# A 2,048-token encoder layer on eight cores: another order of work up to the first block, part of the softmax sums on TensorE, and other layouts of x and output in HBM

### What does this kernel compute?

```python
n1 = rmsnorm(x, g_mix)                                   # (16, 2048, 1024)
q, k, v, u, gates = split(n1 @ w_in)                     # 512, 128, 128, 512, 2048 wide
q, k = rope(rmsnorm(q)), rope(rmsnorm(k))                # 8 query heads, 2 key heads, 64 wide
a = softmax(q k^T / 8) v @ w_attn_up                     # all 2048 keys, both directions
p = (pool(u) @ pool_w * pool_scale) @ w_pool_up          # centred means over 2, 4, 8, 16 tokens
h = x + (sigmoid(g_a) * a + sigmoid(g_p) * p) @ w_out
h = h + cross_attention(rmsnorm(h), rmsnorm(mem))        # 256 memory tokens, 4 heads, 256 wide
h = h + relu(rmsnorm(h) @ w_ff1)**2 @ w_ff2              # 4096 wide
out = rmsnorm(h, g_final)
```

### What was edited?

The first pass of sequence 0 becomes one function, `startup`. It normalises the eight pieces as before, with four x buffers in place of three (the fourth in `U`), and between them issues keys, values, the four query chunks of tokens 0 to 511, the sixteen `u` tiles and the first seven steps of the attention generator. It has two rope buffers for the tables. The rest of that attention runs in the background of the memory stage and of the first gates of block 0, whose order changes to gates 0, 1, 2, then the end of the attention, then ups 0 and 1. In chunks 1 to 3 of that attention, every second exponential tile is summed over keys by TensorE with a matrix of ones, into a PSUM bank; the others stay with VectorE. Of the sixteen copies of `u` from PSUM twelve go to ScalarE. `v_stage` takes its bank from the other rotation. x, mem, the rope tables and the output lie in HBM so that a partition's part of a transfer is contiguous (x pieces: 8 KB in place of 1 KB).

```diff
-    xT = nc.dram_tensor("xT", [2, 1024, 2048], F32, kind="ExternalInput").ap()
-    memT = nc.dram_tensor("memT", [2, 1024, 256], F32, kind="ExternalInput").ap()
+    xH = nc.dram_tensor("xH", [2, 8, 128, 2048], F32, kind="ExternalInput").ap()
+    xB = nc.dram_tensor("xB", [2, 4, 128, 4096], F32, kind="ExternalInput").ap()
+    memB = nc.dram_tensor("memB", [2, 128, 2048], F32, kind="ExternalInput").ap()
...
-    rope_d = nc.dram_tensor("rope", [2, 128, 2048], F32, kind="ExternalInput").ap()
+    rope_d = nc.dram_tensor("rope", [4, 128, 1024], F32, kind="ExternalInput").ap()
...
-    outT = nc.dram_tensor("outT", [2, 1024, 2048], F32, kind="ExternalOutput").ap()
+    outB = nc.dram_tensor("outB", [2, 4, 128, 4096], F32, kind="ExternalOutput").ap()
...
+        RS = dict(t=(Fb[:, 0, :], Fb[:, 1, :], Fb[:, 2, :]), tk=(("Fb", 0), ("Fb", 1), ("Fb", 2)),
+                  sq=PT[:, 0, 0, :], sqk=("PT", 0), cs=cs[:], csk=["cs"], q="cs")
+
+        def rope_mm(wcol, wkey, w, tb, b, R=RS):
             for kc in range(8):
                 mm(ps[:, b, :], w[:, wcol + kc * 128: wcol + (kc + 1) * 128], n1[:, kc, tb * 512:tb * 512 + 512],
                    kc == 0, kc == 7, [wkey] + n1k(tb, kc), [PS(b)])
-            act(PT[:, 0, 0, :], ps[:, b, :], AF.Square, [PS(b)], [("PT", 0)])
-
-        def rope_rest(b, b2, gcol, gscol, dst, dstkey):
-            t0, t1, rt = Fb[:, 0, :], Fb[:, 1, :], Fb[:, 2, :]
-            k0, k1, kr = ("Fb", 0), ("Fb", 1), ("Fb", 2)
-            mm(ps[:, b2, :], bd_bf[:], PT[:, 0, 0, :], True, True, [("PT", 0), "bd"], [PS(b2)])
+            act(R["sq"], ps[:, b, :], AF.Square, [PS(b)], [R["sqk"]])
+            S.live.add(b)
...
+        def load_rope(tb, R=RS):
+            S.dma("sp", lambda e: e.dma_start(out=R["cs"], in_=rope_d[tb].rearrange("p (a t) -> p a t", t=512)),
+                  R["q"], writes=R["csk"])
...
+        XB0 = [(h[:, 0:4, :].rearrange("p a (b n) -> p (a b) n", n=256), [[("h", k)] for k in range(4)], "xh0"),
+               (h[:, 4:8, :].rearrange("p a (b n) -> p (a b) n", n=256), [[("h", k)] for k in range(4, 8)], "xh1"),
+               (xs[:], XSK, "xs"),
+               (U[:, 0:8, :].bitcast(F32).rearrange("p a (b n) -> p (a b) n", n=256),
+                [[("U", k), ("U", k + 1)] for k in range(0, 8, 2)], "xu")]
...
-            b = gbank()
+            b = mbank()
...
+        def startup(at):
+            F = [Fm[:, k, :] for k in range(3)]
+            cs2 = U[:, 12:16, :].bitcast(F32)
+            RA = dict(t=F, tk=[("F", k) for k in range(3)], sq=U[:, 8, :], sqk=("U", 8), cs=cs[:], csk=["cs"], q="cs")
+            RB = dict(RA, cs=cs2.rearrange("p (a b) n -> p a (b n)", a=2), csk=[("U", k) for k in range(12, 16)], q="cs2")
+            load_half(0, 0, XB0)
+            load_bg(P_KV)
+            load_half(0, 1, XB0)
+            load_piece()
+            load_rope(0, RA)
+            load_half(0, 2, XB0)
+            load_half(0, 3, XB0)
+            load_piece()
+            load_rope(1, RB)
+            w_q, wk_q = piece(P_Q)
+            w_u, wk_u = piece(P_U)
+            nu = [0]
+            hold = {}
+            def u(n):
+                for _ in range(n):
+                    kt = nu[0]
+                    nu[0] += 1
+                    u_tile(kt, w_u, wk_u, mbank(), "act" if kt % 4 else "dve")
+            def k_mm(tb):
+                hold["b"] = mbank()
+                rope_mm(0, "wbg", wbg, tb, hold["b"], RA)
+            def k_rope(tb):
+                rope_rest(hold["b"], mbank(), C_GK, C_GKS, kT[:, tb * 512:tb * 512 + 512], ("kT", tb), RB if tb % 2 else RA)
+            def q_mm(ch):
+                hold["b"] = mbank()
+                rope_mm(ch * 1024, wk_q, w_q, 0, hold["b"], RA)
+            def q_rope(ch):
+                rope_rest(hold["b"], mbank(), C_GQ, C_GQS, qb[:, ch, :], ("q", ch), RA)
+            ts(nbg[:], vec[:, C_BG:C_BG + 16], -1.0, ALU.mult, ["vec"], ["nbg"])
             sq256(*XB0[0][0:2], 6)
-            yield
             for i in range(8):
-                x, xk, _ = XB0[i % 3]
-                stat256(gbank(), i % 2, 6)
+                x, xk, _ = XB0[i % 4]
+                stat256(mbank(), i % 2, 6)
                 if i + 1 < 8:
-                    sq256(*XB0[(i + 1) % 3][0:2], 6)
-                kb = kv_mm(i // 2 - 1) if i % 2 == 0 and i > 0 else None
-                apply256(x, xk, C_GMIX, i % 2, n1_out(i), 6)
-                if i + 3 < 8:
-                    load_half(s, i + 3, XB0)
-                if kb is not None:
-                    kv_rest(i // 2 - 1, kb)
-                    load_rope(i // 2)
-                yield
-            kb = kv_mm(3)
-            kv_rest(3, kb)
+                    sq256(*XB0[(i + 1) % 4][0:2], 6)
+                def rows(i=i, x=x, xk=xk):
+                    apply256(x, xk, C_GMIX, i % 2, n1_out(i), 6)
+                    if i + 4 < 8:
+                        load_half(0, i + 4, XB0)
+                if i in (0, 1):
+                    rows()
+                elif i in (2, 4, 6):
+                    tb = i // 2 - 1
+                    k_mm(tb)
+                    v_stage(tb)
+                    k_rope(tb)
+                    rows()
+                    if i == 4:
+                        load_rope(3, RB)
+                        load_piece()
+                        next(at)
+                        u(2)
+                        next(at)
+                    if i == 6:
+                        S.dma("pool", lambda e: e.dma_start(out=ident[:], in_=ident_d), "constc", writes=["ident"])
+                        S.dma("pool", lambda e: e.dma_start(out=band[:], in_=band_d.rearrange("p (a n) -> p a n", n=144)),
+                              "constc", writes=["band"])
+                        S.dma("pool", lambda e: e.dma_start(out=poolw[:], in_=poolw_d.rearrange("p (g d) -> p g d", d=128)),
+                              "constc", writes=["poolw"])
+                        u(2)
+                        next(at)
+                        u(1)
+                elif i == 3:
+                    q_mm(0)
+                    u(1)
+                    q_rope(0)
+                    rows()
+                    q_mm(1)
+                    u(1)
+                    q_rope(1)
+                elif i == 5:
+                    q_mm(2)
+                    u(1)
+                    q_rope(2)
+                    rows()
+                    next(at)
+                    q_mm(3)
+                    release()
+                    u(1)
+                    q_rope(3)
+                    load_rope(2, RA)
+                    next(at)
+                elif i == 7:
+                    u(1)
+                    rows()
+                    mem_load(0)
+                    next(at)
+                    u(2)
+                    load_piece()
+            k_mm(3)
+            v_stage(3)
+            load_bg(P_Q)
+            u(1)
+            k_rope(3)
+            u(2)
+            next(at)
+            u(16 - nu[0])
+            release()
...
+        def attn_gen(c, pe_sum=()):
...
+                if n // 8 in pe_sum:
+                    if k0 == 0:
+                        sbank[0] = mbank()
+                    for e_ in range(2):
+                        mm(ps[e_ * 64:(e_ + 1) * 64, sbank[0], :], ones_bf[:, 0:64], PT[:, r + 1, e_, :], k0 == 0, False,
+                           ["ones", ("PT", r + 1)], [PS(sbank[0])])
+                    if k0 == 0:
+                        copy("dve", acc, PT[:, r, :, :], [("PT", r)], ak)
+                    elif k0 < 14:
+                        tt("dve", acc, acc, PT[:, r, :, :], ALU.add, ak + [("PT", r)], ak)
+                    else:
+                        tt("dve", accb, acc, PT[:, r, :, :], ALU.add, ak + [("PT", r)], [rk])
+                elif k0 == 0:
...
+                b = sbank[0] if ch in pe_sum else mbank()
                 for e_ in range(2):
-                    mm(ps[e_ * 64:(e_ + 1) * 64, b, :], ones_bf[:, 0:64], accb[:, e_, :], True, True, ["ones", rk], [PS(b)])
+                    mm(ps[e_ * 64:(e_ + 1) * 64, b, :], ones_bf[:, 0:64], accb[:, e_, :], ch not in pe_sum, True,
+                       ["ones", rk], [PS(b)])
...
-            src = xT[s].rearrange("(kc p) t -> p kc t", p=128)[:, :, tb * 512:tb * 512 + 512]
+            src = xB[s, tb].rearrange("p (kc t) -> p kc t", t=512)
...
+            if hook is not None:
+                gates(1)
+                gates(2)
+                hook()
+                ups(0)
+                ups(1)
+            for j in range(1 if hook is None else 3, 8):
...
+            dst = outB[s, tb].rearrange("p (kc t) -> p kc t", t=512)
...
-        for n, _ in enumerate(p1_first(0)):
-            if n == 0:
-                ts(nbg[:], vec[:, C_BG:C_BG + 16], -1.0, ALU.mult, ["vec"], ["nbg"])
-            if n in (3, 5, 7, 8):
-                load_piece()
-        S.dma("pool", lambda e: e.dma_start(out=ident[:], in_=ident_d), "constc", writes=["ident"])
```

(112 more changed lines are left out.)

### Where does the old version spend its time?

How to read it: one execution, slowest core, us unless ns; L and a number is a source line. 1 busy time by engine, 2 the same in 40 slices (tenths; PEclk the granted TensorE clock), 3 DMA queues, 4 the chain that set the end, 5 groups by cost and what they waited for, 6 DMA issues and landing times.

```text
span 2610.5 us, 36959 instructions; the slowest of 8 cores (2603.0 to 2610.5 us)
## 1 busy us (share of the span) xinstructions
PE 2303.7 (88%) x11720; PEld 959.4 (37%) x11720; DVE 1467.9 (56%) x1977; ACT 1319.3 (51%) x1931; POOL 592.7 (23%) x478
## 2 busy tenths in 40 slices
PE   4688879997999979987999897999899997998797
PEld 2233333333334333443333433333333333333343
DVE  4585665566565665535487456555645565553423
ACT  4466554375544654454465365447554465445321
POOL 3101214230232213211231120322113120312031
PEclk8788989998999999999999999999999998999899
DMA  7517979962335524364325341335223441336142
GB/s 193 107 29 162 199 176 214 229 202 82 98 129 151 156 74 138 114 184 138 121 98 129 109 152 60 124 118 165 97 97 114 146 152 51 127 113 193 65 146 97
DMA packets 81771, 342.75 MB, mean 131 GB/s; under 512 B 5936, under 2 KB 24496, under 8 KB 54576
## 3 DMA queue, kind: packets, MB, share of 16 engines
q1 hardware_dynamic: 74672, 295.75, 34.4%
q0 software_dynamic: 6912, 44.65, 11.2%
HBM read 338.89 MB, written 46.14 MB: 147 GB/s over the span
## 4 chain that ended last, share of the span: by engine, by line
PE 68%; DVE 11%; DMA 7%; issue 6%; ACT 6%; POOL 1%; DVEq 0%; ACTq 0%; SPq 0%; POOLq 0%
PE ps L274 67%; DVE Fb L291 4%; ACT Fm L288 2%; DMA cs<-rope 2%; DMA wbuf<-wst 2%; DMA outT<-h 1%; DVE xst L795 1%; ACT PT L288 1%; DMA wbuf<-wsc 1%; DVE h L294 1%; DVE U L304 1%; DVE PN L298 1%; ACT Fb L288 1%; DVE Fm L291 1%; DVE Fb L294 1%
## 5 line engine op out<-in xcount | busy, mean ns | idle before, releaser
L274 PE MATMUL ps<-n,wbuf 128*128 128x512 bf16 x3616 | 856.0, 386 | 68.1 <-ACT Fm L288 20.4
L274 PE MATMUL ps<-U,wbuf 128*128 128x512 bf16 (+1 forms) x3456 | 779.9, 379 | 21.3 <-POOL U L291 8.6
L288 ACT ACTIVATE PT<-ps 128x1024 bf16<-128x1024 f32 (+1 forms) x552 | 519.4, 988 | 264.3 <-PE ps L274 244.1
L291 DVE TENSOR_TENSOR Fb<-Fb,PT 128x1024 f32<-128x1024 f32 x448 | 616.2, 1375 | 37.0 <-DVE Fb L291 20.7
L274 PEld LDWEIGHTS ps<-n,wbuf 128*128 128x128 bf16 x3616 | 343.7, 99 | 532.6 <-issue 164.9
L274 PEld LDWEIGHTS ps<-U,wbuf 128*128 128x128 bf16 x3456 | 332.1, 99 | 444.6 <-issue 80.7
L291 POOL TENSOR_TENSOR U<-Fm 128x512 bf16<-128x512 f32 x192 | 249.3, 1299 | 663.5 <-ACT Fm L288 311.3
L298 DVE TENSOR_SCALAR Fm<-ps 128x512 f32<-128x512 f32 x128 | 88.4, 691 | 257.9 <-PE ps L274 246.6
L274 PE MATMUL ps<-qb,kT 64*128 64x512 bf16 x1024 | 165.8, 397 | 20.3 <-ACT PT L288 17.4
L288 ACT ACTIVATE U<-Fm 128x512 bf16<-128x512 f32 x128 | 80.6, 630 | 198.4 <-DVE Fm L298 198.4
L291 POOL TENSOR_TENSOR U<-h 128x512 bf16<-128x512 f32 x64 | 70.3, 1101 | 482.2 <-DVE h L291 425.8
(11 more groups left out here) (99 smaller groups left out, 1764.6 us busy)
## 6 DMA issues: line engine op xcount, KB each, us to landing
wbuf<-wsc SPq DMA_DIRECT2D x154, 1024.0 KB, 4.9
wbuf<-wsc SPq DMA_DIRECT2D x56, 768.0 KB, 5.2
wbuf<-wst POOLq DMA_DIRECT2D x33, 1024.0 KB, 15.9
h<-xT SPq DMA_DIRECT2D x22, 1024.0 KB, 9.2
wsc<-wbuf SPq DMA_DIRECT2D x22, 1024.0 KB, 15.6
outT<-h SPq DMA_DIRECT2D x16, 1024.0 KB, 5.1
xs<-xT SPq DMA_DIRECT2D x10, 1024.0 KB, 10.0
cs<-rope SPq DMA_DIRECT2D x16, 512.0 KB, 7.7
```

Source lines behind the costliest of these rows:

```text
L274: S.op("pe", lambda e: e.matmul(out, lhsT=lhsT, rhs=rhs, start=start, stop=stop), reads, writes)
L288: S.op("act", lambda e: e.activation(out=out, in_=in_, func=func, **kw), reads, writes)
L291: S.op(eng, lambda e: e.tensor_tensor(out=out, in0=in0, in1=in1, op=op), reads, writes)
```

### What were the times without the change?

| what | before |
|---|---|
| time, median of 3 runs | 2605.74 us (2603.12 to 2609.32) |
| the profiled execution's own time | 2612.65 us |
| its span on the slowest core (core 3) | 2610.5 us |
| spans of the 8 cores | 2603.0 to 2610.5 us |
| mean granted TensorE clock of the cores | 0.950 to 0.957 |
| TensorE (PE) busy | 2303.7 us, 88% |
| VectorE (DVE) busy | 1467.9 us, 56% |
| ScalarE (ACT) busy | 1319.3 us, 51% |
| GpSimd (POOL) busy | 592.7 us, 23% |
| chain that ended last | PE 68%, DVE 11%, DMA 7%, issue 6%, ACT 6% |

### What was expected?

No single engine was taken as full in the first 240 us; rope-table waits, then VectorE's running sum, set the pace. Gains of 30 and 25 us sum to 55 us, against some 3 us lost: 2554 us, range 2525 to 2588.

### What happened to the run time?

The edit saved 0.89% of the run time.

| what | before | after |
|---|---|---|
| time, median | 2607.53 us | 2583.80 us |
| ratio, with its 95% interval | | 0.9911 [0.9891, 0.9930] |
| the profiled execution's own time | 2612.65 us | 2583.73 us |
| its span on the slowest core | 2610.5 us | 2582.2 us |
| mean granted TensorE clock of the cores | 0.950 to 0.957 | 0.960 to 0.963 |

The kernel became 23.7 us faster (0.9%), less than half of the 52 to 54 us that were forecast, and inside 2% the two would be called the same. The times are those of the two kernels run together. In some runs of every kernel one die shows a lower granted clock and takes longer (one of the four of after took 2793.9 us); such runs are left out of the ratios, and such a die (the second in the profile with the x pieces issued first) is not read.

A forecast was written before the change was run, and what follows sets the result against it.

The forecast's parts named there:

- So I count 25 of the 33 us: First attention, chunks 1 to 3: 24 additions of 1.375 us leave VectorE, 33 us, of which 25 count as gained.
- on an engine that has room: First attention, chunks 1 to 3: 48 added narrow matmuls, in pairs, cost TensorE some 5 to 10 us by estimate.
- the next floor: First attention, after VectorE's sum: ScalarE's 64 exponentials of 988 ns, 63 us, plus copies of u.
- The rope term: First 95 us: three waits for a rope table, in sum 44 us; a second rope buffer gains 30 of them.
- the loads themselves: Start of sequence 0: loads still have to come, so only 30 of the 44 us of rope waits count as gained.
- The sum: Before block 0: the gains from rope waits and VectorE additions together, 55 us off.
- matter little outside the start: Layout of the rows of x and output: claimed to matter little outside the start, with no size given.
- Against it stand some 3 us: Block 0: waits for cast weights, 11.36 and 19.98 us, and later freed slots from holding back ups 0 and 1 cost some 3 us.

### Why was the prediction half right?

**Direction and place: right.** The forecast was a gain made before block 0 by better overlap and kept to the end. By the median of the cores the up projection of block 0 starts 26 us earlier, and the last output leaves 26 us earlier. The time lies inside the range that was given, but the gain is less than half of the one forecast.

**Main cause of the measured outcome.** The 23.7 us come from two parts of the change, mostly before block 0: the new order of work, and the long rows (x, mem, rope tables and output laid out so that a partition's part of a transfer is contiguous). The new order without the long rows gives 19 us (ratio 0.9928), the long rows alone in the kernel before 16 us (0.9940), both together 24 us; by the mean span of a core it is 18, 14 and 28 us, so how far the two parts overlap stays open. Putting softmax sums on TensorE, which the forecast had as nearly half of the gain, gives nothing: the changed kernel has 0.9894 without it and 0.9911 with it.

**The step that failed: "So I count 25 of the 33 us", for the 24 additions that go from VectorE to TensorE, "on an engine that has room".** Measured, the term is 0 in the changed kernel and 5 us in the kernel before. The forecast took VectorE's sum for the pace of the first attention, and TensorE's room from the average over 240 us, in which it is busy for 160. In the attention itself, 124 to 213 us of the kernel before, TensorE was busy for 75 of 89 us. So 14 us at most could be had, and the moved matmuls used up some 10 of them (48 of 0.39 us that partly overlap). With the sums alone moved in the kernel before, VectorE was busy for 48 us in place of 76, while the last three chunks of the attention took 79.7 us in place of 84.0 and the kernel 5 us less. In the new order VectorE has 20 us to spare in that stretch even with all additions on it, and these chunks take 74.8 us with the sums on VectorE and 75.4 with them on TensorE. What paces them there is in part ScalarE: with half of its exponentials left out they took 67.6 us. The forecast had named ScalarE as the next floor, at 63 us for all four chunks. No engine is full in that stretch, so no engine's busy time alone was the floor.

**The rope term, "30 of the 44 us as gained": not borne out as a term.** The three waits for the rope table did vanish. But the end of the attention's first chunk came only 1.5 us earlier, since the time went into other work (the u tiles) and into one new wait. The forecast let only 14 us come back for "the loads themselves". The changed kernel issues four x pieces, two rope tables and three casts of weights at once, and TensorE idles 31 of the first 40 us (26 before) at a DMA share of 0.91. Issuing the x pieces ahead of the weights brought the third piece 7 us earlier and the kernel nothing, since the fourth piece then landed 1 us later and the first rope table 10 us. The gain came behind it: 9 us in the other three chunks, and some 15 us between the attention's end and the up projection, because pooling and gates of block 0 now run inside the attention. The forecast has no term for the latter, and no run tried it by itself.

**The sum was never held against what remained.** Up to the up projection before had 237.9 us, with TensorE busy for 157.9 and idle for 80.0. A gain of 55 us asks for 183 us. The changed kernel has 148.3 us of TensorE work there, and 31 us of idle time at the start, in sum 179. The forecast thus left 4 us of idle time for the 143 us behind the first 40. In fact 212.8 us are 148.3 busy and 64.5 idle: 15.5 us of the gain are idle time, and 9.6 us are busy time, which shrank although 34 more matmuls are recorded. The mean granted clock rose from 0.83 to 0.94; the same pooling matmul takes 222 ns in place of 321.

**The long rows, "matter little outside the start": too small.** In the kernel before they are worth 15.7 us by the ratio, about 8 of them at the start and 2 to 4 where the first pass of sequence 1 runs in the background. On top of the new order they are worth 4 us by the ratios and 9 to 10 by the times of the kernels and the spans of their cores.

**The wait for cast weights in block 0, "Against it stand some 3 us": not seen.** The two such waits on the chain, 11.4 and 20.0 us, became one of 14.5 us. The gain at the first output, 25 us by the median of the cores, was that of the up projection within 1 us.

### What carries over to other kernels?

Before savings on waits are added up, hold them against the idle time of the busiest engine in that same stretch, not in the average around it, and charge it with the work that is moved there: in this one TensorE was idle for 14 us of 89 and got 10 us of new matmuls, whatever VectorE was relieved of. Time each part of a change alone as well, the dull one too: the layout in HBM, a change of a few lines, brought half to two thirds of what the whole change did. When many transfers are issued at once at the start, their order chooses which one is late; here another order with the same volume left the time as it was.

### What did the runs show of the hardware?

Transfers of 1 MB with 1 KB rows in HBM, to 128 partitions, landed in 8.6 us, with 8 KB rows in 7.1 us in the same order of work (medians of ten on a core, and of the eight cores). Short rows also hold up the issuing queue: behind two x pieces and a rope table, the issue of the next x piece took 7.0 to 9.3 us with 1 KB rows and 0.6 to 1.4 us with 8 KB rows.

Casts from float32 to bf16 weigh more than their size. In the first 32 us of the changed kernel, with two casts of 1 MB and one of 0.5 MB under way, the cores' transfers wrote mostly 180 to 250 GB/s; when the casts were done the rate rose to 280 to 420. This is the view of the transfers of after, 0 to 40 us, in 40 slices of 1 us (share of the engines in tenths, then GB/s), its queues (packets, MB, share of the engines; the casts are on the software queue), and its issues:

```profile
DMA  0029489999999999899999999999999799999962
GB/s 0 0 41 139 115 303 295 270 217 193 250 233 238 233 209 234 176 225 233 184 205 193 221 246 221 221 229 221 213 238 238 262 410 369 332 344 283 418 238 74
...
q1 hardware_dynamic: 1152, 6.34, 51.5%
q0 software_dynamic: 432, 2.62, 39.5%
...
wbuf<-wst POOLq DMA_DIRECT2D x2, 1024.0 KB, 25.6
xs<-xH SPq DMA_DIRECT2D x1, 1024.0 KB, 30.1
```

MB and GB/s count what is written (2.62 MB for the three casts), and a cast reads twice that. For a MB written the casts took 15% of the engines' 40 us, the other transfers 8%, so a cast cost 1.9 times as much. The third x piece, issued at 2.93 us, landed only at 33 us. The Trainium skill ("DMA: Bandwidth & Descriptors", Queues, rings and completion order) says that an engine serves its queues by turns, a packet at a time; by that a transfer on one queue is slowed by what is pending on another. The runs agree: with the two casts of 1 MB issued at 10 and 18 us in place of 2 and 3, and the rope table behind it, that piece landed at 25.8 us in place of 32.8 (core 1).
